# One decoder layer on one core: the expert gather reads high and low parts of the unnormed residual

### What does this kernel compute?

```python
def _rmsnorm(x, g):
    y = xf * lax.rsqrt(jnp.mean(xf * xf, axis=-1, keepdims=True) + EPS)
    return (y * g.astype(jnp.float32)).astype(x.dtype)
...
h = h + mix @ w_out[l]                       # h is (256, 2048) after the meta tokens are dropped
u2 = _rmsnorm(h, norm2_g[l])
h = h + hier_moe(u2, ...)
...
def hier_moe(u, w_rg, b_rg, w_re, b_re, w_g, w_u, w_d):
    p_group = jax.nn.softmax(xt @ w_rg + b_rg)              # 4 groups, the best is taken
    e_logits = ...take the group's 8 of (xt @ w_re + b_re)
    p_e = jax.nn.softmax(e_logits, axis=-1)
    top_v, top_i = lax.top_k(p_e, TOP_K)                    # 2 experts of 8
    top_v = top_v / jnp.sum(top_v, axis=-1, keepdims=True)
    ...
    for each expert e:
        hg = silu(xt @ w_g[e]) * (xt @ w_u[e])              # (tokens, 512)
        y += (hg * combine_e) @ w_d[e]                      # (tokens, 2048)
```

### What was edited?

The residual itself, not the normed rows, is split into high and low parts (`rh`, `rl`), one quarter at a time as the output projection goes on. Norm2's weight is applied when the gathered rows leave PSUM (`g2x`), its root is carried with each slot (`rscale`, from two more small matmuls for each expert) and applied to the gate in the Silu and to the product. The two experts are chosen on the logits, and the softmax values of the choice are worked out beside it and used at the end. The small rank matmuls take fp32r operands. The gather runs in four quarters over five PSUM banks, and the gate units of expert 0 stand between its quarters. The low halves of the first two expert units are made after the routing. The transposed residual `u2t` has half its former room. The diff, cut to its core:

```diff
+        def gather_bank(k):
+
+            return bank[(2, 3, 4, 5, 1)[k % 5]]
...
-                ins.then_inc(quarters_sq, 1)
-
-            def resid_t(n):
-                for i in (2 * n, 2 * n + 1):
-                    act.wait_ge(u2_t, i + 1)
...
+            def resid_t(i):
+
+                act.wait_ge(u2_t, i + 1)
+                if i >= 4:
+                    act.wait_ge(logit_parts, i // 2 - 1)
+                k = 2 * i % (KD // 2)
+                act.copy(u2t[:, k:k + 2, :].rearrange("p k l -> p (k l)"), bank[4 + i % 2][:, :]).then_inc(u2t_a, 1)
...
+            resid_t(6)
             squares(D // 512 - 1)
             root(5, stat2[:, 0:TT], stat[:, 0:TT])
-            resid_t(D // 512 - 1)
-            hi_unit(act, U_EXP)
...
-            act.wait_ge(route_d, 1)
-            for t in range(TT):
-                ins = act.activation(rt["ge"][:, t, :], rt["gp"][:, t, :], ACT.Exp, bias=esum[:, t:t + 1],
-                                     accum_out=esum[:, 2 + t:3 + t])
-            ins.then_inc(route_a, 1)
...
-
-            for n in range(D // 512):
-                act.wait_ge(u2_ready, TT * (n + 1))
-                for t in range(TT):
-                    act.copy(u2h[:, t, 512 * n:512 * (n + 1)], u2[:, t, 512 * n:512 * (n + 1)]).then_inc(u2h_ready, 1)
-
-            for k in range(0, KD, 2):
+                own(act.activation(rt["ge"][:, t, :], rt["gp"][:, t, :], ACT.Exp, bias=esum[:, t:t + 1],
+                                   accum_out=esum[:, 2 + t:3 + t]))
...
+                own(act.activation(rt["pt"][:, t, :], rt["top"][:, t, 0:2], ACT.Exp, bias=esum[:, 4 + t:5 + t]))
+            act.sem_inc(route_a, 1)
+
+            def gathered_out(k):
                 act.wait_ge(xall_mm, k + 1)
-                ins = act.copy(xall[:, k, 0:2 * SEQ], bank[2 + k % 4][:, :])
-                ins.then_inc(xall_a, 1)
+                act.activation(xall[:, k, 0:2 * SEQ], gather_bank(k)[:, :], ACT.Copy,
+                               scale=g2x[:, k:k + 1]).then_inc(xall_a, 1)
 
...
                 act.wait_ge(gate_ready, n + 1)
-                act.activation(gate_sb[:, :], gate_sb[:, :], ACT.Silu).then_inc(silu_e, 1)
+                act.wait_ge(rscale_ready, n + r + 1)
+                act.activation(gate_sb[:, :], gate_sb[:, :], ACT.Silu, scale=rscale[:, 0:1]).then_inc(silu_e, 1)
...
+            def first_rows_hi(q, r):
+                ks = slice(4 * q, 4 * q + 4)
+                (expert_rows_hi(SLOTS * r, ks)).then_inc(xs0_hi, 1)
+
+            for q in range(4):
+                gathered_out(4 * q)
+                gathered_out(4 * q + 2)
+                act.wait_ge(xall_d, 2 * q + 2)
+                act.wait_ge(xall_a, 2 * q + 2)
+                first_rows_hi(q, 0)
+                if q in (1, 2):
+                    hi_of(act, first_unit(1 + q, 0))
             act.wait_ge(routed, 1)
             n_rounds = act.value_load(nrounds[0:1, 0:1], min_val=1, max_val=SEQ // SLOTS)
...
                 act.wait_ge(window_next, r + 1)
-                act.wait_ge(xall_a, KD // 2)
-                act.wait_ge(xall_d, KD // 2)
                 act.wait_ge(pad_ready, 1)
-                for q in range(4):
-                    expert_rows_hi(SLOTS * r, slice(4 * q, 4 * q + 4)).then_inc(xs0_hi, 1)
-                for i in range(2, 8):
+                for i in range(4, 8):
                     hi_of(act, first_unit(i, r))
...
+            def rows_lo(n):
+                for t in range(TT):
+                    dve.wait_ge(rh_ready, TT * n + t + 1)
+                    dve.tensor_tensor(rl[:, t, 512 * n:512 * (n + 1)], resid[:, t, 512 * n:512 * (n + 1)],
+                                      rh[:, t, 512 * n:512 * (n + 1)].bitcast(F32), ALU.subtract).then_inc(rl_ready, 1)
...
-            dve.wait_ge(quarters_sq, D // 512)
+            dve.wait_ge(u2_t, 8)
+            dve.wait_ge(logit_parts, 2)
+            dve.tensor_copy(u2t[:, 6:8, :].rearrange("p k l -> p (k l)"), bank[5][:, :]).then_inc(u2t_d, 1)
+            dve.wait_ge(resid_ready, D // 512)
+            rows_lo(D // 512 - 1)
+
+
+            dve.wait_ge(quarters_sq, TT * (D // 512))
             own(dve.tensor_reduce(stat[:, 0:TT], sq2[:, :, :], AX, ALU.add))
...
-            def normed(n):
-                s = slice(512 * n, 512 * (n + 1))
-                for t in range(TT):
-                    dve.scalar_tensor_tensor(out=u2[:, t, s], in0=resid[:, t, s], scalar=stat2[:, t:t + 1],
-                                             in1=g2b[:, s], op0=ALU.mult, op1=ALU.mult).then_inc(u2_ready, 1)
-
-            def normed_lo(n):
-                s = slice(512 * n, 512 * (n + 1))
-                dve.wait_ge(u2h_ready, TT * (n + 1))
-                dve.wait_ge(u2_ready, TT * (n + 1))
-                for t in range(TT):
-                    dve.tensor_tensor(u2l[:, t, s], u2[:, t, s], u2h[:, t, s].bitcast(F32),
-                                      ALU.subtract).then_inc(u2l_ready, 1)
-
-            dve.wait_ge(masks_ready, 7)
-
-            lo_unit(dve, U_EXP)
+            dve.wait_ge(masks_ready, 16)
...
             lg = rt["lg"]
-            for t in range(TT):
-                own(dve.scalar_tensor_tensor(out=lg[:, t, :], in0=bank[6 + t][:, 0:G + E], scalar=stat2[:, t:t + 1],
-                                             in1=br[:, :], op0=ALU.mult, op1=ALU.add))
+            beside(dve.scalar_tensor_tensor(out=lg[:, 0, :], in0=bank[6][:, 0:G + E], scalar=stat2[:, 0:1],
+                                            in1=br[:, :], op0=ALU.mult, op1=ALU.add))
+            own(dve.scalar_tensor_tensor(out=lg[:, 1, :], in0=bank[7][:, 0:G + E], scalar=stat2[:, 1:2],
+                                         in1=br[:, :], op0=ALU.mult, op1=ALU.add))
             own(dve.tensor_copy(rt["gp"][:, :, 0:G], lg[:, :, 0:G]))
-            for t in range(TT):
-                own(dve.max(rt["gm"][:, t, :], rt["gp"][:, t, :]))
-                own(dve.max_index(gix[:, t, :], rt["gm"][:, t, :], rt["gp"][:, t, :]))
...
-            own(dve.tensor_reduce(esum[:, 8:10], rt["sel8"][:, :, :], AX, ALU.max))
-            dve.tensor_scalar(esum[:, 4:6], esum[:, 8:10], -1.0, None, ALU.mult).then_inc(route_d, 1)
-            normed(0)
-            dve.wait_ge(route_a, 2)
-            own(dve.reciprocal(esum[:, 10:12], esum[:, 2:4]))
-            own(dve.reciprocal(esum[:, 12:14], esum[:, 6:8]))
-            own(dve.tensor_tensor(rt["pe"][:, :, :], rt["pe"][:, :, :],
-                                  esum[:, 12:14][:, :, None].broadcast_to([P, TT, 8]), ALU.mult))
-            for t in range(TT):
-                own(dve.max(rt["top"][:, t, :], rt["pe"][:, t, :]))
-                own(dve.max_index(tix[:, t, :], rt["top"][:, t, :], rt["pe"][:, t, :]))
+            beside(dve.max(rt["top"][:, 0, :], rt["sel8"][:, 0, :]))
+            own(dve.max(rt["top"][:, 1, :], rt["sel8"][:, 1, :]))
...
-            dve.tensor_tensor(rt["mm"][:, :, :], rt["m0"][:, :, :], rt["m1"][:, :, :], ALU.add).then_inc(route_d, 1)
-            for n in range(1, D // 512):
-                normed(n)
+            dve.tensor_tensor(mm[:, :, :], rt["m0"][:, :, :], rt["m1"][:, :, :], ALU.add).then_inc(route_d, 1)
+            dve.tensor_scalar(esum[:, 0:TT], rt["gm"][:, :, 0], -1.0, None, ALU.mult).then_inc(route_d, 1)
+            dve.tensor_scalar(esum[:, 4:6], rt["top"][:, :, 0], -1.0, None, ALU.mult).then_inc(route_d, 1)
...
+                ins = dve.scalar_tensor_tensor(out=rowid[:, t, 0:E], in0=rt["m0"][:, t, :], scalar=rowbase[:, t, 0:1],
+                                               in1=rt["t32"][:, t, :], op0=ALU.mult, op1=ALU.add)
...
             dve.wait_ge(ranks, 1)
             dve.wait_ge(route_d, 3)
             for t in range(TT):
...
+
                 dve.wait_ge(idn_mm, n + 1)
+                dve.tensor_copy(rscale[:, :], bank[7][0:SLOTS, 1:2]).then_inc(rscale_ready, 1)
                 dve.tensor_tensor(idn[:, bass.ds(e, 1)], bank[7][0:SLOTS, 0:1], empty[0:SLOTS, :],
                                   ALU.add).then_inc(idn_ready, 1)
...
+            def gathered_out(k):
+                dve.wait_ge(xall_mm, k + 1)
+                dve.tensor_scalar(xall[:, k, 0:2 * SEQ], gather_bank(k)[:, :], g2x[:, k:k + 1], None,
+                                  ALU.mult).then_inc(xall_d, 1)
+
             n_rounds = dve.value_load(nrounds[0:1, 0:1], min_val=1, max_val=SEQ // SLOTS)
+            lo_unit(dve, U_EXP)
             picked(0)
-            for n in range(D // 512):
-                normed_lo(n)
             lo_unit(dve, U_EXP + 1)
-
-            for t in range(TT):
-                for k in range(2):
-                    own(dve.tensor_scalar(esum[:, 20 + 2 * t + k:21 + 2 * t + k], rowno[:, :],
-                                          float(k * SEQ + t * P) - BIG, None, ALU.add))
-                own(dve.tensor_scalar(rt["t32"][:, t, :], rt["m1"][:, t, :], esum[:, 21 + 2 * t:22 + 2 * t], None, ALU.mult))
```

(195 more changed lines are left out.)

119 lines of the change are left out of this document (73 added, 46 removed).

### What does the profiler show before the change?

The page is one execution under the profiler, slowest core; times in us unless marked ns, Lnnn a source line. Parts: engine busy times, 40 slices in busy tenths (PEclk is TensorE's granted clock), DMA queues, the critical chain, the costliest instruction groups (busy, mean ns, idle before and its releaser), DMA issues.

```text
span 1586.4 us, 22785 instructions
## 1 busy us (share of the span) xinstructions
PE 1455.1 (92%) x6798; PEld 1007.0 (63%) x6798; DVE 1222.8 (77%) x1542; ACT 1024.4 (65%) x1336; POOL 305.7 (19%) x106
## 2 busy tenths in 40 slices
PE   6999999999995889999999999999999999999981
PEld 4999999989884655555555555555555555555550
DVE  4664455655546689989998999899989998998974
ACT  4554434435444577878787878778777878787852
POOL 3000000000000003222422232223223322323230
PEclk9999999999996999999999999999999999999996
DMA  9854555636651389999999999999999999999964
GB/s 214 217 150 129 133 139 155 160 107 213 211 184 55 146 341 404 406 406 395 406 403 412 399 409 406 407 397 401 409 412 402 400 413 408 400 404 408 393 287 160
DMA packets 172797, 487.88 MB, mean 308 GB/s; under 512 B 14080, under 2 KB 112432, under 8 KB 122304
## 3 DMA queue, kind: packets, MB, share of 16 engines
q1 hardware_dynamic: 169120, 478.52, 79.9%
q0 software_dynamic: 3632, 8.76, 1.9%
HBM read 480.94 MB, written 18.87 MB: 315 GB/s over the span
## 4 chain that ended last, share of the span: by engine, by line
PE 69%; DVE 17%; issue 11%; DMA 1%; DVEq 1%; ACT 0%; SPq 0%; ACTq 0%; POOLq 0%
PE bank L1835 14%; DVE lo L415 11%; PE bank L1814 10%; PE bank L1815 8%; PE bank L1550 6%; PE bank L1552 6%; PE bank L1551 6%; DVE yrow L1417 3%; PE bank L1825 3%; PE bank L1853 2%; PE bank L1826 2%; PE bank L1760 2%; PE bank L1758 2%; PE bank L1759 2%; PE bank L1803 1%
## 5 line engine op out<-in xcount | busy, mean ns | idle before, releaser
L415 DVE TENSOR_TENSOR lo<-raw,hi 128x1024 fp32r<-128x1024 f32 x636 | 733.4, 1206 | 3.8 <-ACT hi L409 3.3
L409 ACT CAST hi<-raw 128x1024 fp32r<-128x1024 f32 x636 | 631.5, 1047 | 92.0 <-PE bank L1815 86.0
L1814 PE MATMUL bank<-hi,xs 128*128 128x512 f32 x1024 | 437.5, 427 | 48.7 <-DVE lo L415 45.3
L1815 PE MATMUL bank<-lo,xs 128*128 128x512 f32 x1024 | 406.9, 397 | 0.0
L1814 PEld LDWEIGHTS bank<-hi,xs 128*128 128x128 f32 x1024 | 193.4, 189 | 188.4 <-DVE lo L415 147.7
L374 DVE TENSOR_TENSOR lo<-raw,hi 128x1024 fp32r<-128x1024 f32 x134 | 163.2, 1224 | 191.1 <-ACT hi L366 190.7
L644 POOL DMA_INDIRECT expert_rows<-yrow,idx x32 | 206.4, 6449 | 523.5 <-DVE yrow L1417 507.6
L366 ACT CAST hi<-raw 128x1024 fp32r<-128x1024 f32 x134 | 139.5, 1048 | 182.7 <-PE bank L1552 140.9
L1550 PE MATMUL bank<-uh,hi 128*128 128x272 f32 (+1 forms) x784 | 227.6, 290 | 2.9 <-DVE lo L374 2.9
L1835 PE MATMUL bank<-raw,hf 128*64 128x512 f32 x512 | 226.6, 595 | 0.0
L1551 PE MATMUL bank<-ul,hi 128*128 128x272 f32 (+1 forms) x784 | 224.4, 286 | 0.0
(11 more groups left out here) (304 smaller groups left out, 1243.2 us busy)
## 6 DMA issues: line engine op xcount, KB each, us to landing
raw<-in_w_exp_gate_dram SPq DMA_DIRECT2D x128, 1024.0 KB, 7.9
raw<-in_w_exp_up_dram SPq DMA_DIRECT2D x128, 1024.0 KB, 6.8
raw<-in_w_exp_down_dram SPq DMA_DIRECT2D x128, 1024.0 KB, 7.9
raw<-in_w_in_dram SPq DMA_DIRECT2D x48, 1024.0 KB, 6.0
raw<-in_w_out_dram SPq DMA_DIRECT2D x16, 1024.0 KB, 5.0
yk<-expert_rows SPq DMA_DIRECT2D x8, 512.0 KB, 8.0
resid<-in_x_dram SPq DMA_DIRECT2D x1, 2048.0 KB, 9.1
resid<-in_x_dram POOLq DMA_DIRECT2D x1, 2048.0 KB, 10.7
```

The lines of the kernel that those rows point to most:

```text
L409: act.copy(hi[(u.h0 + s) % SPLIT][:, :], raw[u.slot][:, s * HALF:(s + 1) * HALF]).then_inc(hi_ready, 1)
L415: dve.tensor_tensor(lo[(u.h0 + s) % SPLIT][:, :], raw[u.slot][:, s * HALF:(s + 1) * HALF], hi[(u.h0 + s) % SPLIT][:, :].bitcast(F32), ALU. ...
L1814: pe.matmul(bank[b][:, :], x, part(hi[g], i % 2, 512), start=(q == 0 and i == 0), stop=False)
L1815: ins = pe.matmul(bank[b][:, :], x, part(lo[g], i % 2, 512), start=False, stop=(q == 3 and i == 3))
```

### How fast was the old version?

| | before |
|---|---|
| time, median of 3 runs | 1586.04 us (1585.06 to 1590.84) |
| profiled execution: time, span | 1588.13 us, 1586.4 us |
| PE (TensorE matmul) busy | 1455.1 us, 92% |
| DVE (VectorE) busy | 1222.8 us, 77% |
| ACT (ScalarE) busy | 1024.4 us, 65% |
| mean granted TensorE clock | 0.975 of full speed |
| HBM traffic | 487.88 MB, 308 GB/s over the span |

### What happened to the run time?

New time over old: 1.031, so slower.

The changed kernel takes 1637.24 us (median of 4 runs, 1629.29 to 1639.63) against 1586.39 us for the kernel before (median of 4, 1585.06 to 1590.84): a ratio of 1.031 (95% interval 1.027 to 1.035), 3.1% slower. The profiled execution is the shortest of the four, 1629.29 us with a span of 1627.4 us; its mean granted clock is 0.941 (0.935 to 0.938 in the other three), that of before 0.975.

A forecast was written before the change was run, and what follows sets the result against it. It took weight loads to bound the experts and the idle load stretch at 500 to 540 us to be on the path; earlier loads, with per-expert extras hidden, gain 14 to 15 us net, giving 1571 us, range 1564 to 1579.

The forecast's parts named there:

- The opening: Before the expert loop's steady part: one-hot near 500 us, expert 0's gate done near 531, loads back near 518; net 14 to 15 us gained.
- The slow clock: TensorE's clock of 0.63 and 0.83 in the opening, predicted to stay with the early matmuls.
- the start of the gather: After routing: predicted to move to about 500 us, from about 517.5 us estimated for the kernel before.
- Extra work for each expert should hide behind the loads: In the expert loop: two tiny matmuls and one copy for each expert, predicted to be hidden behind the weight loads.
- the loads set the pace of the experts: From 660 to 1540 us: experts run at the pace of weight loads, DMA busy 0.99 at 402 GB/s.
- the strongest way to the other side: In the expert loop: extras and the root wait exposed, 0.6 us for each of 32 experts, 19 us, giving 1591 us.
- slower: Whole kernel: the outcome of a slower time, given a chance of 0.03.

### Why was the prediction wrong?

The main cause of the measured outcome: in each expert step (one turn of the loop over the experts) the change put 0.71 us more of VectorE's time between the low part of the expert's rows and the fifth half unit of its gate product, that is, the first half of its third gate unit, for which TensorE waits longest. That wait grew from 1.10 to 1.80 us in each of the 30 steps from the second on, and after it the clock of TensorE fell to half in 21 of the 29 steps that were read, for about 3.4, 6.8 or 10.2 us each. In the profiled execution (1629.3 us) that took about 48 us; the longer step at full clock took another 9 us, and the opening gave back 16 us, in sum the 41 us by which the two profiled spans differ. The medians, 1637.2 and 1586.4 us, differ by 51 us; the executions that make up the rest have no trace. With the block of row numbers, picks and slot scale (0.46 us on VectorE) put later in the step, and nothing else altered, the changed kernel took 1580.4 us instead of 1637.2 us at a clock of 1.00. The same harm is done with none of the change in the kernel: a useless addition of 0.73 us put at the early place in the kernel before took it from 1586.1 to 1667.0 us, and put at a later place to 1607.3 us, at a clock of 1.00.

**The opening (it came out, with one misreading).** I expected the one-hot, the matrix that gathers each expert's rows, at about 500 us, the gate of expert 0 done near 531 us instead of 545 us, loads of expert 1 from about 518 us instead of 541.5 us, and 14 to 15 us net. The second one-hot was done at 500.1 us, the gate of expert 0 at 525.9 us, the loads restarted at 515.5 us, and TensorE's long wait in the second expert step ended 16.3 us earlier. The slow clock, which I had expected to stay with the early matmuls, was milder too: 0.88 and 0.91 in the two windows from 500 us on, 0.63 and 0.83 before. What I had misread is the start of the gather: I put it at about 517.5 us in the kernel before, but its first matmul starts at 511.45 us there and at 499.09 us in the changed kernel, so that it moved by 12 us and not by 17:

```profile
511.45 1.21 PE L1803 MATMUL bank<-onehot,u2h 128*128 128x512 f32 x2 [9.74 <-DVE u2l L1301]
```

```profile
499.09 0.79 PE L1870 MATMUL bank<-onehot,rh 128*128 128x512 f32 x1 [3.23 <-DVE onehot L1419]
```

With the block late and the root left out of the hidden product, where little else is left of the loss, the kernel took 1573.4 us, 13.3 us less than before.

**"Extra work for each expert should hide behind the loads" (the step that failed, first half).** I took a DMA share of 0.99 and 402 GB/s as proof that the loads set the pace of the experts, and put the extra work at nothing. The page of the kernel before already spoke against it. This is its row of the chain of work that ended last, by engine:

```profile
PE 69%; DVE 17%; issue 11%; DMA 1%; DVEq 1%; ACT 0%; SPq 0%; ACTq 0%; POOLq 0%
```

The loads are 1% of that chain, and between 600 and 1500 us they are no part of it. They did not leave room: a useless 0.73 us on VectorE, late in the step, lengthened each step from 31.45 to 32.12 us, 0.67 us, at clock 1.00, while the DMA share stayed at 0.99 and its rate went from 405 to 396 GB/s. The step is a chain that passes through VectorE, and what is put into the chain counts nearly in full. In the changed kernel that was 0.32 us for each step (31.77 instead of 31.45 us at full clock), 9 us in all: 0.24 us vanished when the product with the root was replaced by the plain one (most of that is the pause ahead of it, 0.29 instead of 0.10 us). What makes that pause longer was not tested.

**The same sentence, second half: the clock.** I put the slow clock only into the opening, where the profile before shows 0.63 and 0.83, and read the 1.00 of the expert steps as a given. It holds with one wait of 1.10 us in each step, and still with one of 1.35 us, but not with one of 1.56 us or more. I had seen that the loop got new work, and priced it, as the strongest way to the other side, at 0.6 us for each expert and 1591 us. The work itself cost less than that (0.32 us for each step); the price of what it does to the clock, 48 us, was missing, and I gave "slower" a chance of 0.03. What I overlooked in the change is a move, not an addition: the block with the two picks, some 0.4 us in the kernel before too, went from behind unit 8 to behind unit 0, ahead of the row sums and of the fifth half unit for which TensorE already waited longest.

The Trainium skill, page "TensorE: Matmul & The Clock Gate", section "HAM oscillation — how this bites in real kernels", describes a loop in which a wait at the same place of every tile drops the clock again and again, so that the cost is paid once for each tile. This case's traces agree in kind: a fall in 21 of 29 steps after waits of 1.80 us, none after waits of 1.10 to 1.35 us. They differ in size: in the page's loop the waits are of about 3 to 5 us and every tile has a fall, while here a wait of 1.80 us was enough for most steps and one of 1.56 us for 6 of 29.

What stays open: what exactly the chip counts. Shown is that a longer wait at this place brings more falls (0 of 29 at 1.35 us, 6 at 1.56 us, 21 at 1.76 and 1.80 us), in one profiled execution of each kernel. It is not the sum of the waits in a step: with the useless addition at the later place they come to 2.0 us, the longest of them 1.10 us, and no step falls; in the changed kernel they come to 1.8 us, in one piece. Whether a wait as long at another place of the step would do the same was not tested. Nor does anything in the program, whose steps are alike, tell why one step falls and the next does not.

### What carries over to other kernels?

In a loop whose clock is full, look up TensorE's longest wait in one turn before anything is put ahead of it: here a step with 0.46 us of bookkeeping there took 33.4 us on average, and 31.8 us with the same bookkeeping later. Small work that another engine needs only later belongs behind the instruction that TensorE waits for, so keep the useful part of such a change (here the opening, 16 us) and put its bookkeeping late. That made this change a small gain, 1580.4 us against 1586.1 us; the longer step took back most of the rest. A DMA share of 0.99 does not show that the loads set the pace. Look whether the loads are in the chain that ended last, and add a piece of useless work to the engine in question: if the step grows by nearly all of it, the loads left no room.

### What did the runs show of the hardware that I had not expected?

- A wait of 1.76 to 1.80 us, once in some 32 us, on an engine that is busy 94 to 95% of the time (842 and 851 of 900 us in the two kernels) was enough to halve TensorE's clock in most turns of the loop. A fall cost 1.2, 2.7 or 3.5 us, in step with 3.4, 6.8 or 10.2 us at low clock: 35 to 40% of the low time. Why it is not half was not looked into.
- The low clock does not begin with the wait: in the step shown, matmuls ran at full speed until 1.7 us after the wait's end, and only then took 0.63 us instead of 0.40 us each. In the 21 falls of that trace the clock went down 0.5 to 1.8 us after the end of the wait.
- The kernels with falls vary more from run to run. The three of them spread over 9.5 to 11.0 us (the changed one over 10.3 us, with mean clocks of 0.935 to 0.941), the four without over 1.5 to 5.8 us. That the number of falls is what varies is likely, but each kernel has a single trace.
